# Refilling the expert weight slots in two halves, on semaphores that fire half-way through each product

## The chip, the cores and the metric

The kernel runs on one core of a Trainium2 chip. The metric is the device time of one execution in microseconds (us); lower is better. One core has five engines that run side by side and meet at semaphores: PE (TensorE, matrix products), DVE (VectorE), ACT (ScalarE), POOL (GpSimd) and SP (SyncE, which here only issues transfers). Transfers are carried out by 16 DMA engines that serve the core's queues.

## The reference

Two small transformer blocks follow each other on 256 tokens of width 1024. The first has two layers; each is a mixer (windowed attention beside a short convolution) and a mixture of 32 experts, from which every token takes two. The change touches the experts alone:

```python
N_EXPERT_GROUPS, EXPERTS_PER_GROUP, TOP_K, D_EXPERT = 4, 8, 2, 512

def expert_block(args):
    xb, e = args
    return (jax.nn.silu(xb @ w_gate[e]) * (xb @ w_up[e])) @ w_down[e]
...
y_assign = y_slots[dest] * g_sorted[:, None].astype(h.dtype)
y = jax.ops.segment_sum(y_assign, tok_sorted, num_segments=t)
```

w_gate and w_up of an expert are 1024 x 512 and its w_down 512 x 1024 numbers of 4 bytes, 2 MB (2,097,152 bytes) each. Both layers read all 32 experts, so an expert stage moves 96 weights of 2 MB.

## The kernel before

The stages run one after the other: mix0, moe0, mix1, moe1, final, and then the second block's feed-forward, pool and attention stages (ffn00, pool, ffn01, ffn10, nsa, ffn11). moe0 and moe1 are the expert stages.

**Pairs.** The 32 experts of a layer are taken as 16 pairs; each expert has room for 64 tokens (CAP), so a pair fills the 128 partitions. For one pair PE does, in this order: the gate products of both experts (`wide(4, ...)`, L1059, 32 matmuls), the up products (`wide(5, ...)`, L1059 again, 32 matmuls), the additions of the pair before into the output (`combine`, L1084), transposes (L1101, L1108), the gathering of the next pair's tokens (`gather`, L1046) and the down products (`down`, L1074, two column halves c of 16 matmuls). ACT takes the silu after the gate products, DVE multiplies by the up products.

**Slots and queue.** Weights live in ten slots of 16 KB in each of the 128 partitions: six in `ring`, four in `work`. The loads of a stage are numbered i = 0 to 95 in the order gate, gate, up, up, down, down of each pair, and load i goes to slot i modulo 10. All of them are issued by SP, in this order, on one queue (`fill`, L592, one `dma_start` each). Loads 0 to 9 go out as slots come free in the mixer before. Load i from 10 on waits until PE has used load i - 10 up: SP waits on `gate_done`, `up_done` or `down_done` of that load's pair. Since 10 modulo 6 is 4, a slot freed by gate weights takes down weights, one freed by up weights takes gate weights, and one freed by down weights takes up weights.

**What a load looks like.** `expert_src` gives every partition a run of 16 KB that lies together in HBM, and the slot takes it as one run too: gate and up weights as 8 rows of 512 numbers (2 KB), down weights as 4 rows of 1024 (4 KB). A load of a whole slot is therefore 128 runs of 16 KB.

**Signals.** PE adds to `gate_done` after the last gate product of a pair, to `up_done` after its last up product and to `down_done` after each column half. SP waits for both column halves (`signals`). The one exception is the first pair of a stage: its gate products add to `gate_done` after every quarter (FIRST = 4), and loads 10 and 11 go out as four quarters each of 512 KB, in runs of 4 KB (L616 to L619).

PE waits for a weight where it uses it (`loaded[r]`, 16 for each load). In the stages after the experts, weights of the mixer and of ffn00 come by the same queue, as rows of 512 numbers (2 KB) or 1024 numbers (4 KB): the ffn gate and up weights, as most of w_in, in runs of 2 KB, the ffn down weights in runs of 4 KB.

Of the kernel before, what the change touches and what calls it, by code (L numbers as in the profile page):

```python
# [17 lines left out]
KT = D // P  # L18
# [7 lines left out]
PAIRS = NE // 2  # L26
# [7 lines left out]
SLOTS = 10  # L34
SPARE = SLOTS - 1
FIRST = 4
HALF = 2048
# [93 lines left out]
def build(nc, a, out, stages):  # L131
    ctx = ExitStack()
    with ctx:
# [187 lines left out]
        M = expert_sems("moe", SLOTS)  # L321
# [206 lines left out]
        def _(sp):  # L528
            w = Follow()
# [38 lines left out]
            def pair_used(s, which):  # L568

                return {"gate": s.gate_done, "up": s.up_done, "down": s.down_done}[which]  # L570

            def signals(which):
                return 2 if which == "down" else 1
# [11 lines left out]
            def fill(l, i, pair, part=None):  # L585
                which, e = PAIR[i % 6]
                r, k = slot_order(l)[i % SLOTS], 4 if which == "down" else KT
                to, piece = slot_of(r, k), expert_src(l, 2 * pair + e, which)
                if part is not None:
                    rows_ = slice(part * k // FIRST, (part + 1) * k // FIRST)  # L590
                    to, piece = to[:, rows_, :], piece[:, rows_, :]
                sp.dma_start(to, piece).then_inc(M.loaded[r], 16)  # L592
# [6 lines left out]
            def moe_loads(l):  # L599
                order = slot_order(l)  # L600

                def refill(i, pair):

                    which, e = PAIR[(i - SLOTS) % 6]
                    if e == 0:
                        sp.wait_ge(pair_used(M, which), w.to(pair_used(M, which), signals(which)))
                    fill(l, i, pair)

                for i in range(1, SLOTS):
                    if order[i] < RING:  # L610
                        wait_free(order[i])
                    elif order[i] == RING:
                        sp.wait_ge(S.out_made, w.to(S.out_made, 7))
                        w.past(S.out_made)
                    fill(l, i, i // 6)
                for part in range(FIRST):  # L616
                    sp.wait_ge(M.gate_done, w.to(M.gate_done))
                    for i in (SLOTS, SLOTS + 1):
                        fill(l, i, i // 6, part)  # L619
                first = SLOTS + 2  # L620
                with sp.Fori(0, 2) as q:
                    w.enter(q, {M.gate_done: 5, M.up_done: 5, M.down_done: 10})
                    for i in range(first, first + 30):
                        refill(i, q * 5 + i // 6)
                    w.leave(2)
                for i in range(first + 60, 6 * PAIRS):
                    refill(i, i // 6)

                left = {"gate": 1, "up": 1, "down": 2}
                for i in range(6 * PAIRS - SLOTS, 6 * PAIRS):  # L630
                    which, e = PAIR[i % 6]
                    r = order[i % SLOTS]
                    if r < RING or (r == SPARE and l == 0):
                        counts = e == 0 or (which == "gate" and l == 1)
                        free[r] = (pair_used(M, which), left[which] if counts else 0, None)

            def more_loads(l):
                s = OV[l]
                sp.wait_ge(S.flag_ready, w.to(S.flag_ready))
                most = sp.value_load(flag[0:1, l:l + 1], min_val=0, max_val=SEQ)  # L640
                with sp.If(most > CAP):

                    sp.wait_ge(M.gate_done, w.after(M.gate_done, 1))
                    sp.wait_ge(M.up_done, w.after(M.up_done, 2))
                    sp.wait_ge(M.down_done, w.after(M.down_done, 4))
                    v = Follow()
                    pair_loads(l, s, 0, False, v)
                    with sp.Fori(1, MORE * PAIRS) as q:
                        v.enter(q, {s.gate_done: 1, s.up_done: 1, s.down_done: 2}, first=1)
                        pair_loads(l, s, (q % PAIRS) * 2, True, v)  # L650
                        v.leave(MORE * PAIRS - 1)

                    sp.wait_ge(s.gate_done, v.to(s.gate_done))
                    sp.wait_ge(s.up_done, v.to(s.up_done))
                    sp.wait_ge(s.down_done, v.to(s.down_done, 2))

            def mixer_loads(l):
# [4 lines left out]
                for j, (part, width, used, k) in enumerate(loads):  # L662
                    r = MIX_RAW[l][j % 3]
# [12 lines left out]
                if l:  # L676
                    w.past(M.up_done)
                    w.past(M.down_done, 2)
# [117 lines left out]
        def _(pe):  # L796
# [241 lines left out]
            def experts(s, f, passes, y_high, where, period, parts=1):  # L1038

                share = KT // parts  # L1040
                def gather():
# [8 lines left out]

                def wide(bank, slots, halves=False):

                    for r in slots:
                        pe.wait_ge(s.loaded[r], f.to(s.loaded[r], 16))
                    for k in range(KT):
                        if halves and k % 4 == 0:
                            pe.wait_ge(s.x_made, f.to(s.x_made))
                        for e in range(2):
                            last = pe.matmul(PS[e * CAP:(e + 1) * CAP, bank, :], xs[:, k, e * CAP:(e + 1) * CAP],  # L1059
                                             slot_of(slots[e], KT)[:, k, :], start=(k == 0), stop=(k == KT - 1))  # L1060
                        if halves and k % share == share - 1 and k < KT - 1:
                            last.then_inc(s.gate_done, 1)
                    return last

                def down(slots, last_pair):
                    hint = pe.mark_branch_hint_location() if last_pair and s is M else None
                    for r in slots:
                        pe.wait_ge(s.loaded[r], f.to(s.loaded[r], 16))
                    for c in range(2):
# [18 lines left out]
                def one_pair(p, last_pair=False):  # L1088

                    behind = p > 0  # L1090
                    slots = where(p)
                    wide(4, slots[0:2], halves=(p == 0)).then_inc(s.gate_done, 1)
                    if behind:
                        pe.wait_ge(s.marks_made, f.to(s.marks_made))
                    wide(5, slots[2:4]).then_inc(s.up_done, 1)
                    if behind:
# [16 lines left out]
                    pe.wait_ge(s.hT_made, f.to(s.hT_made))  # L1113
                    return down(slots[4:6], last_pair)

                pe.wait_ge(s.onehot, f.to(s.onehot))
                gather()
                one_pair(0)
                if parts > 1:
                    for r in where(1)[4:6]:  # L1120
                        f.past(s.loaded[r], 16 * (parts - 1))
                one_pair(1)
                each = {s.onehot: 1, s.x_made: 2, s.marks_made: 1, s.y_made: 2, s.h_made: 1, s.onehot_g: 1, s.hT_made: 1}
                per = {signal: n_ * period for signal, n_ in each.items()}
                for p in range(period):
                    for r in where(p):
                        per[s.loaded[r]] = per.get(s.loaded[r], 0) + 16
                rounds = (passes - 3) // period
# [15 lines left out]
            def moe(l):  # L1144
# [25 lines left out]
                order = slot_order(l)  # L1170
                past_more = experts(M, w, PAIRS, y_high[l], lambda p: [order[(6 * p + j) % SLOTS] for j in range(6)], 5, FIRST)
                pe.wait_ge(S.flag_ready, w.to(S.flag_ready))
# [422 lines left out]
        def _(act):  # L1595
# [188 lines left out]
            def experts(s, f, passes, y_high):  # L1784
                def take_x():

                    for b in range(2):
                        act.wait_ge(s.gathered, f.to(s.gathered))
                        copy(xs[:, 4 * b:4 * b + 4, :].rearrange("p k s -> p (k s)"), PS[:, 6 + b, :]).then_inc(s.x_made, 1)

                def one_pair(last_pair=False):

                    act.wait_ge(s.gate_done, f.to(s.gate_done))
                    act.activation(EB.sg, PS[:, 4, :], ACT.Silu).then_inc(s.silu_done, 1)
# [8 lines left out]

                if s is M:
                    f.past(s.gate_done, FIRST - 1)
                take_x()
                per = {s.gate_done: 1, s.gathered: 2, s.h_turned: 1, s.marks_made: 1, s.down_done: 2}
                with act.Fori(0, passes - 1) as p:
# [282 lines left out]
        def _(v):  # L2091
# [311 lines left out]

            def experts(s, f, passes, pos, gate, y_high):

                def one_pair(e, last_pair=False):
# [10 lines left out]
                    v.wait_ge(s.silu_done, f.to(s.silu_done))  # L2417
                    v.wait_ge(s.up_done, f.to(s.up_done))
                    v.tensor_tensor(EB.h, PS[:, 5, :], EB.sg, ALU.mult).then_inc(s.h_made, 1)  # L2419
# [8 lines left out]
                with v.Fori(0, passes - 1) as p:  # L2428
                    f.enter(p, {s.onehot: 1, s.onehot_g: 1, s.gathered: 2, s.silu_done: 1, s.up_done: 1, s.oh_turned: 1,
                                s.y_high: 2})  # L2430
                    one_pair(2 * p)
                    f.leave(passes - 1)
# [442 lines left out]
```

## Time and profile before

| what | before |
|---|---|
| time, median of 3 runs | 2091.48 us (2090.43 to 2098.28) |
| time of the profiled execution | 2096.5 us |
| its span, first to last instruction | 2094.7 us |
| mean granted TensorE clock | 0.992 |
| PE busy, share of the span | 98% |
| moved by DMA | 599.27 MB |

The profile is that of one execution, 1.8 us longer outside its span than inside and 5.0 us above the median of the timed runs. The trace gives the start, the length and the wait of every instruction, who ended that wait, and for any stretch of time the busy time of the engines, the granted clock, the busy share of the 16 DMA engines and the GB/s that they moved.

### The profile page before, as it was taken

Reading aid. Unit: us, or ns where it says so; the run is one execution under the profiler, and the core shown is the slowest. Engines: PE = TensorE matmul, PEld = TensorE weight load, DVE = VectorE, ACT = ScalarE, POOL = GpSimd, SP = SyncE. Lnnn points to the kernel's source line nnn. Section 1 sums busy time; section 2 is a strip of 40 time slices with the busy share of each in tenths; the row PEclk is TensorE's granted clock in tenths of the full one; section 3 lists DMA queues with packets and bytes.
Section 4 is the critical chain, followed back from the end, with each engine's and each line's share of the span. In section 5 each row is a group of like instructions: output and inputs, shape, how many; then the busy total and the mean of one; then the engine's idle time right before and its main releaser. Section 6 shows DMA issues by size and latency. Waiting matters only on the chain.

```text
span 2094.7 us, 29280 instructions
## 1 busy us (share of the span) xinstructions
PE 2042.7 (98%) x12366; PEld 1442.0 (69%) x12366; DVE 875.7 (42%) x1252; ACT 696.6 (33%) x980; POOL 29.3 (1%) x36
## 2 busy tenths in 40 slices
PE   8999999999999999999998999999999999999998
PEld 7854444434498544444445999899989997758998
DVE  5831111111277111111114656655575567455555
ACT  5521111111254111111113333533353345454333
POOL 1100000000000000000000001000000000000000
PEclk9999999999999999999999999999999999999999
DMA  8699999999947999999999552745366235604620
GB/s 288 235 376 428 427 428 428 429 428 428 413 165 301 376 428 429 426 429 429 427 428 402 207 201 71 282 180 201 108 244 235 92 139 171 242 1 164 239 100 20
DMA packets 119371, 599.27 MB, mean 286 GB/s; under 512 B 6651, under 2 KB 22267, under 8 KB 95212
## 3 DMA queue, kind: packets, MB, share of 16 engines
q1 hardware_dynamic: 116914, 592.01, 70.6%
q0 software_dynamic: 1952, 5.78, 0.8%
q8 instruction: 75, 1.23, 0.2%
q14 instruction: 20, 0.16, 0.0%
q10 hardware_dynamic: 410, 0.09, 0.0%
HBM read 596.81 MB, written 1.05 MB: 285 GB/s over the span
## 4 chain that ended last, share of the span: by engine, by line
PE 81%; DMA 12%; DVE 6%; ACT 1%; issue 0%; ACTq 0%; SPq 0%; DVEq 0%
PE PS L1238 22%; PE PS L1059 15%; PE PS L1252 9%; PE PS L1074 9%; DMA ring<-in_w_expert_up 7%; PE PS L1046 4%; DMA work<-in_w_expert_up 4%; PE PS L903 3%; PE PS L1084 2%; PE PS L955 2%; PE PS L1377 2%; PE PS L1264 2%; PE PS L1569 1%; PE PS L1195 1%; DVE ring_r L2198 1%; DMA ring<-in_nsa_cmp_wv 1%
## 5 line engine op out<-in xcount | busy, mean ns | idle before, releaser
L1601 ACT ACTIVATE split<-ring 128x2048 fp32r<-128x2048 f32 x132 | 253.1, 1920 | 402.7 <-PE PS L1238 268.8
L1059 PE MATMUL PS<-ring,xs 128*64 128x512 f32 x1216 | 366.7, 597 | 9.8 <-DMA ring<-in_w_expert_up 6.6
L2156 DVE TENSOR_TENSOR split<-ring,split 128x2048 fp32r<-128x2048 f32 x132 | 304.1, 2304 | 167.8 <-ACT split L1601 162.6
L1238 PE MATMUL PS<-hT_high,split 128*128 128x256 f32 x2560 | 329.2, 281 | 0.4 <-DVE split L2156 0.4
L1238 PEld LDWEIGHTS PS<-hT_high,split 128*128 128x128 f32 x2560 | 316.5, 189 | 3.4 <-DVE split L2156 0.6
L1059 PE MATMUL PS<-work,xs 128*64 128x512 f32 x832 | 285.0, 604 | 5.1 <-DMA work<-in_w_expert_up 4.1
L1059 PEld LDWEIGHTS PS<-ring,xs 128*64 128x64 f32 x1216 | 117.9, 138 | 185.3 <-issue 185.3
L1252 PE MATMUL PS<-split,ffn_hid 128*128 128x512 f32 x864 | 202.6, 390 | 0.0
L2419 DVE TENSOR_TENSOR work<-PS,work 128x512 f32<-128x512 f32 x32 | 22.1, 692 | 388.9 <-PE PS L1059 388.9
L1252 PEld LDWEIGHTS PS<-split,ffn_hid 128*128 128x128 f32 x864 | 159.8, 188 | 31.6
L1238 PE MATMUL PS<-hT_low,split 128*128 128x256 f32 x1280 | 178.4, 282 | 0.0
L1059 PEld LDWEIGHTS PS<-work,xs 128*64 128x64 f32 x832 | 91.2, 139 | 124.5 <-issue 124.2
L2425 DVE SCALAR_TENSOR_TENSOR y_low<-PS,work,y_high 128x512 fp32r<-128x512 f32 x64 | 48.1, 751 | 307.0 <-ACT y_high L1802 307.0
L1074 PE MATMUL PS<-ring,work 128*64 128x512 f32 x576 | 170.0, 596 | 0.0
L1238 PEld LDWEIGHTS PS<-hT_low,split 128*128 128x128 f32 x1280 | 163.6, 189 | 0.0
L1074 PE MATMUL PS<-work 128*64 128x512 f32 x448 | 141.7, 596 | 0.0
L1601 ACT ACTIVATE work<-PS 128x512 f32<-128x512 f32 (+2 forms) x81 | 43.2, 549 | 290.6 <-PE PS L1101 275.9
L1046 PE MATMUL PS<-work,hp 128*128 128x128 f32 x1024 | 119.7, 276 | 0.4 <-DVE work L2398 0.4
L1046 PEld LDWEIGHTS PS<-work,hp 128*128 128x128 f32 x1024 | 116.8, 192 | 1.3 <-issue 1.3
L1802 ACT ACTIVATE y_high<-PS,work 128x512 fp32r<-128x512 f32 x64 | 44.0, 687 | 186.2 <-PE PS L1074 186.2
L1074 PEld LDWEIGHTS PS<-ring,work 128*64 128x64 f32 x576 | 51.8, 137 | 74.2 <-issue 72.0
L1074 PEld LDWEIGHTS PS<-work 128*64 128x64 f32 x448 | 43.5, 137 | 57.4 <-issue 55.9
(331 smaller groups left out, 2139.7 us busy)
## 6 DMA issues: line engine op xcount, KB each, us to landing
ring<-in_w_expert_gate SPq DMA_DIRECT2D x38, 2048.0 KB, 25.8
ring<-in_w_expert_up SPq DMA_DIRECT2D x38, 2048.0 KB, 25.0
ring<-in_w_expert_down SPq DMA_DIRECT2D x34, 2048.0 KB, 27.9
work<-in_w_expert_gate SPq DMA_DIRECT2D x26, 2048.0 KB, 28.5
work<-in_w_expert_up SPq DMA_DIRECT2D x26, 2048.0 KB, 22.8
work<-in_w_expert_down SPq DMA_DIRECT2D x26, 2048.0 KB, 30.2
ring<-in_ffn_w_gate SPq DMA_DIRECT2D x20, 2048.0 KB, 9.0
ring<-in_ffn_w_up SPq DMA_DIRECT2D x20, 2048.0 KB, 8.6
```

The source lines that it names most:

```text
L903: last = pe.matmul(PS[:, bank, (c % 2) * SEQ:(c % 2 + 1) * SEQ], wv[:, k, c * P:(c + 1) * P], hx[:, k, :], start=(n_ == 0 and k == 0), sto ...
L955: last = pe.matmul(PS[:, bank + h, :], src[:, c, t * P:(t + 1) * P], wv[:, c, h * 512:(h + 1) * 512], start=(n_ == 0 and c == 0), stop=(n_ ...
L1046: last = pe.matmul(PS[:, 6 + b, (k % 4) * P:(k % 4 + 1) * P], hp[:, t, k * P:(k + 1) * P], EB.OH[:, t, :], start=(t == 0), stop=(t == 1))
L1059: last = pe.matmul(PS[e * CAP:(e + 1) * CAP, bank, :], xs[:, k, e * CAP:(e + 1) * CAP], slot_of(slots[e], KT)[:, k, :], start=(k == 0), st ...
L1074: last = pe.matmul(PS[e * CAP:(e + 1) * CAP, 6 + c, :], EB.hT[:, k, e * CAP:(e + 1) * CAP], slot_of(slots[e], 4)[:, k, c * 512:(c + 1) * 512],
L1084: last = pe.matmul(PS[:, 2 * t + c, :], marks[:, t * P:(t + 1) * P], y[:, c, :], start=(start and y is y_high), stop=False, skip_group_che ...
L1238: last = pe.matmul(PS[:, bank, ft * SEQ:(ft + 1) * SEQ], split_cols(b, kind, part)[:, k, ft * P:(ft + 1) * P], hx[:, k, :], start=(n_ == 0 ...
L1252: last = pe.matmul(PS[:, 2 * t + c, :], ffn_hid[:, b % 2, hpart, ft, t * P:(t + 1) * P], wv[:, ft, c * 512:(c + 1) * 512], start=(b == 0 a ...
L1601: return act.activation(o, i, ACT.Copy)
L1802: act.activation(y_high[:, c, :], PS[:, 6 + c, :], ACT.Copy, scale=EB.gs[:, 0:1]).then_inc(s.y_high, 1)
L2156: v.tensor_tensor(at[:, 1], src, at[:, 0], ALU.subtract).then_inc(S.w_low, 1)
L2425: v.scalar_tensor_tensor(y_low[:, c, :], PS[:, 6 + c, :], EB.gs[:, 0:1], y_high[:, c, :], ALU.mult, ALU.subtract).then_inc(s.y_made, 1)
```

## The change

All loads from number 10 on come as two halves of 1 MB. SP waits for the first half signal of the freed weights, issues the first half of both experts' loads, waits for the second signal and issues the second halves. To give those signals PE adds to `gate_done` and `up_done` after the fourth and the eighth row of every pair's products (`down_done` already had two). PE waits for 32 instead of 16 where a load came in halves; ACT and DVE wait for the second of the two signals, as they did for the only one. The quarters of the first pair are gone, and it is refilled in halves as all others are.

Which half of a slot is free after the first signal depends on what was in it. Gate and up products go through the rows in order, so the first four rows are free: half the partition's 16 KB run, 8 KB. Down products go by column halves, so what is free of each 4 KB row is its first 2 KB; the up weights that take this slot come with rows 0, 2, 4, 6 first and rows 1, 3, 5, 7 second (`slice(part, None, HALVES)`), each row 2 KB.

```diff
-FIRST = 4
+HALVES = 2
...
                 if part is not None:
-                    rows_ = slice(part * k // FIRST, (part + 1) * k // FIRST)
+                    freed = PAIR[(i - SLOTS) % 6][0]
+                    rows_ = slice(part, None, HALVES) if freed == "down" else \
+                        slice(part * k // HALVES, (part + 1) * k // HALVES)
                     to, piece = to[:, rows_, :], piece[:, rows_, :]
...
                 def refill(i, pair):
-                    which, e = PAIR[(i - SLOTS) % 6]
-                    if e == 0:
-                        sp.wait_ge(pair_used(M, which), w.to(pair_used(M, which), signals(which)))
-                    fill(l, i, pair)
+                    used = pair_used(M, PAIR[(i - SLOTS) % 6][0])
+                    for part in range(HALVES):
+                        sp.wait_ge(used, w.to(used))
+                        fill(l, i, pair, part)
+                        fill(l, i + 1, pair, part)
...
-                for part in range(FIRST):
-                    sp.wait_ge(M.gate_done, w.to(M.gate_done))
-                    for i in (SLOTS, SLOTS + 1):
-                        fill(l, i, i // 6, part)
...
+                def landed(slots, first):
+                    for j, r in enumerate(slots):
+                        pe.wait_ge(s.loaded[r], f.to(s.loaded[r], 16 * (1 if first + j < SLOTS else parts)))
...
-                        if halves and k % share == share - 1 and k < KT - 1:
-                            last.then_inc(s.gate_done, 1)
-                    return last
+                        if (k + 1) % (KT // parts) == 0:
+                            last.then_inc(s.gate_done if which == "gate" else s.up_done, 1)
```

Two places of SP's queue show it (`ring` and `work` are the slots, the shape is that of one load; ISA, REGISTER_ALU and branch rows belong to the loop). The first is the start of an expert stage. Before the change the last of the first ten loads was followed by quarters; two of the four quarter steps stand here.

```order
L592 DMA ring<-in_w_expert_up 128x4096 [waits y_done] x2
L592 DMA work<-in_w_expert_down 128x1024 [waits gate_done_moe]
L592 DMA ring<-in_w_expert_down 128x1024
L592 DMA work<-in_w_expert_down 128x1024 [waits gate_done_moe]
L592 DMA ring<-in_w_expert_down 128x1024
```

The same place after the change:

```order
L594 DMA ring<-in_w_expert_up 128x4096 [waits y_done] x2
L619 UNCONDITIONAL_BRANCH
L619 ISA
L594 ISA [waits gate_done_moe]
L594 DMA work<-in_w_expert_down 128x2048
L594 ISA
L594 DMA ring<-in_w_expert_down 128x2048
L608 REGISTER_ALU
L594 ISA [waits gate_done_moe]
L594 DMA work<-in_w_expert_down 128x2048
```

Four steps of 1024 numbers a partition became two of 2048, and the first waits for half of the gate products where it waited for a quarter. The second place is the steady state: one round of refills in the later pairs of a stage, before the change.

```order
L592 DMA ring<-in_w_expert_gate 128x4096 [waits up_done_moe]
L592 DMA work<-in_w_expert_gate 128x4096
L592 DMA work<-in_w_expert_up 128x4096 [waits down_done_moe]
L592 DMA work<-in_w_expert_up 128x4096
L592 DMA ring<-in_w_expert_down 128x4096 [waits gate_done_moe]
L592 DMA ring<-in_w_expert_down 128x4096
```

And the same round after it:

```order
L594 DMA ring<-in_w_expert_gate 128x2048 [waits up_done_moe]
L594 DMA work<-in_w_expert_gate 128x2048
L594 DMA ring<-in_w_expert_gate 128x2048 [waits up_done_moe]
L594 DMA work<-in_w_expert_gate 128x2048
L594 DMA work<-in_w_expert_up 128x4x512 [waits down_done_moe]
L594 DMA work<-in_w_expert_up 128x4x512
L594 DMA work<-in_w_expert_up 128x4x512 [waits down_done_moe]
L594 DMA work<-in_w_expert_up 128x4x512
L594 DMA ring<-in_w_expert_down 128x2048 [waits gate_done_moe]
L594 DMA ring<-in_w_expert_down 128x2048
```

Each load is two rows now: the gate and down weights one run of 2048 numbers (8 KB) a partition, the up weights four runs of 512 (2 KB). Twice as many of the rows wait; the order of the weights is the same.

## Rows read from the trace of the kernel before

**Rows 1.** The page: the span in 40 slices of 52.4 us, DMA share and GB/s.

```profile
DMA  8699999999947999999999552745366235604620
GB/s 288 235 376 428 427 428 428 429 428 428 413 165 301 376 428 429 426 429 429 427 428 402 207 201 71 282 180 201 108 244 235 92 139 171 242 1 164 239 100 20
```

**Rows 2.** Chain of waits, moe0, order of time: start us, us, what.

```profile
153.62 13.73 PE PS L1059 x64
...
180.73 13.73 PE PS L1059 x64
...
398.17 33.98 DMA ring<-in_w_expert_up
432.29 7.09 PE PS L1059 x32
...
511.90 38.66 DMA work<-in_w_expert_up
550.70 7.09 PE PS L1059 x32
...
560.58 7.09 PE PS L1074 x32
```

**Rows 3.** PE in order of time, moe0's up products: last column wait and releaser.

```profile
432.29 7.09 PE L1059 MATMUL PS<-ring,xs 128*64 128x512 f32 x32 [0.61 <-DMA ring<-in_w_expert_up]
...
461.66 8.79 PE L1059 MATMUL PS<-work,xs 128*64 128x512 f32 x32 [2.05 <-DMA work<-in_w_expert_up]
...
491.01 0.61 PE L1059 MATMUL PS<-work,xs 128*64 128x512 f32 x1 [0.33 <-DMA ring<-in_w_expert_up]
...
521.14 8.49 PE L1059 MATMUL PS<-ring,xs 128*64 128x512 f32 x32 [2.70 <-DMA ring<-in_w_expert_up]
```

**Rows 4.** Windows: stretch, us, busy of each engine, PEclk, DMA share, GB/s.

```profile
128.00:162.00 34.00, 33.11 (x172) 13.77 (x170) 3.85 (x9) 6.86 (x9) 0.00 (x0) 1.00 0.90 345
162.00:540.00 378.00, 372.32 (x1938) 174.18 (x1936) 51.41 (x120) 67.78 (x95) 0.00 (x0) 0.99 1.01 428
...
688.00:722.00 34.00, 33.11 (x174) 13.75 (x170) 3.92 (x10) 7.00 (x10) 0.00 (x0) 1.00 0.91 348
722.00:1100.00 378.00, 371.98 (x1942) 174.27 (x1940) 51.88 (x121) 68.10 (x95) 0.00 (x0) 1.00 1.01 428
1118.00:1128.00 10.00, 10.00 (x50) 4.42 (x48) 2.20 (x4) 1.28 (x2) 0.00 (x0) 1.00 1.04 383
1120.00:1122.00 2.00, 2.00 (x12) 1.64 (x12) 0.69 (x1) 0.31 (x1) 0.00 (x0) 1.00 1.03 376
1128.00:1136.00 8.00, 6.29 (x34) 3.42 (x30) 4.52 (x4) 5.71 (x8) 0.53 (x1) 1.00 1.04 402
```

**Rows 5.** SP's queue in order of time: start of moe0, end of moe1.

```profile
129.19 0.33 SPq L592 DMA_DIRECT2D work<-in_w_expert_down  x1
...
130.90 0.33 SPq L592 DMA_DIRECT2D work<-in_w_expert_down  x1
...
134.34 0.33 SPq L592 DMA_DIRECT2D work<-in_w_expert_down  x1
...
1088.86 0.39 SPq L546 DMA_DIRECT2D ring<-in_ffn_w_gate  x1
1102.24 12.70 SPq L546 DMA_DIRECT2D ring<-in_ffn_w_up  x1
1114.98 7.62 SPq L546 DMA_DIRECT2D ring<-in_ffn_w_down  x1
```

**Rows 6.** Windows as in group 4, two stretches at the start of moe0.

```profile
128.00:130.00 2.00, 2.00 (x12) 0.72 (x10) 0.00 (x0) 1.21 (x1) 0.00 (x0) 1.00 0.42 172
130.00:132.00 2.00, 2.00 (x13) 0.59 (x10) 0.00 (x0) 0.00 (x0) 0.00 (x0) 1.00 0.81 205
```

**Rows 7.** SP's waits, the largest of the expert stages: us, times, longest.

```profile
SPq L592 <- PE PS L1059: 389.4, 64, 20.6
SPq L592 <- PE PS L1074: 341.9, 28, 12.6
```

More of the change, by code:

```diff
@@ L615, in moe_loads @@
                     fill(l, i, i // 6)
-                for part in range(FIRST):
-                    sp.wait_ge(M.gate_done, w.to(M.gate_done))
-                    for i in (SLOTS, SLOTS + 1):
-                        fill(l, i, i // 6, part)
-                first = SLOTS + 2
                 with sp.Fori(0, 2) as q:
-                    w.enter(q, {M.gate_done: 5, M.up_done: 5, M.down_done: 10})
-                    for i in range(first, first + 30):
+                    w.enter(q, {M.gate_done: 10, M.up_done: 10, M.down_done: 10})
+                    for i in range(SLOTS, 4 * SLOTS, 2):
                         refill(i, q * 5 + i // 6)
                     w.leave(2)
-                for i in range(first + 60, 6 * PAIRS):
+                for i in range(7 * SLOTS, 6 * PAIRS, 2):
                     refill(i, i // 6)
-                left = {"gate": 1, "up": 1, "down": 2}
+                left = {"gate": 2, "up": 2, "down": 2}
                 for i in range(6 * PAIRS - SLOTS, 6 * PAIRS):
@@ L641, in more_loads @@
                 with sp.If(most > CAP):
-                    sp.wait_ge(M.gate_done, w.after(M.gate_done, 1))
-                    sp.wait_ge(M.up_done, w.after(M.up_done, 2))
+                    sp.wait_ge(M.gate_done, w.after(M.gate_done, 2))
+                    sp.wait_ge(M.up_done, w.after(M.up_done, 4))
                     sp.wait_ge(M.down_done, w.after(M.down_done, 4))
@@ L676, in mixer_loads @@
                 if l:
-                    w.past(M.up_done)
+                    w.past(M.up_done, 2)
                     w.past(M.down_done, 2)
@@ L1038, in experts @@
             def experts(s, f, passes, y_high, where, period, parts=1):
-                share = KT // parts
                 def gather():
@@ L1049, in gather, with wide @@
                         last.then_inc(s.gathered, 1)
-                def wide(bank, slots, halves=False):
-                    for r in slots:
-                        pe.wait_ge(s.loaded[r], f.to(s.loaded[r], 16))
+                def landed(slots, first):
+                    for j, r in enumerate(slots):
+                        pe.wait_ge(s.loaded[r], f.to(s.loaded[r], 16 * (1 if first + j < SLOTS else parts)))
+                def wide(bank, slots, which, pair):
+                    landed(slots, 6 * pair + (0 if which == "gate" else 2))
                     for k in range(KT):
-                        if halves and k % 4 == 0:
+                        if which == "gate" and pair == 0 and k % 4 == 0:
                             pe.wait_ge(s.x_made, f.to(s.x_made))
@@ L1060, in wide, with down @@
                                              slot_of(slots[e], KT)[:, k, :], start=(k == 0), stop=(k == KT - 1))
-                        if halves and k % share == share - 1 and k < KT - 1:
-                            last.then_inc(s.gate_done, 1)
-                    return last
-                def down(slots, last_pair):
+                        if (k + 1) % (KT // parts) == 0:
+                            last.then_inc(s.gate_done if which == "gate" else s.up_done, 1)
+                def down(slots, pair, last_pair):
                     hint = pe.mark_branch_hint_location() if last_pair and s is M else None
-                    for r in slots:
-                        pe.wait_ge(s.loaded[r], f.to(s.loaded[r], 16))
+                    landed(slots, 6 * pair + 4)
                     for c in range(2):
@@ L1091, in one_pair @@
                     slots = where(p)
-                    wide(4, slots[0:2], halves=(p == 0)).then_inc(s.gate_done, 1)
+                    wide(4, slots[0:2], "gate", p)
                     if behind:
                         pe.wait_ge(s.marks_made, f.to(s.marks_made))
-                    wide(5, slots[2:4]).then_inc(s.up_done, 1)
+                    wide(5, slots[2:4], "up", p)
                     if behind:
@@ L1113, in one_pair @@
                     pe.wait_ge(s.hT_made, f.to(s.hT_made))
-                    return down(slots[4:6], last_pair)
+                    return down(slots[4:6], p, last_pair)
                 pe.wait_ge(s.onehot, f.to(s.onehot))
@@ L1118, in experts @@
                 one_pair(0)
-                if parts > 1:
-                    for r in where(1)[4:6]:
-                        f.past(s.loaded[r], 16 * (parts - 1))
                 one_pair(1)
@@ L1126, in experts @@
                     for r in where(p):
-                        per[s.loaded[r]] = per.get(s.loaded[r], 0) + 16
+                        per[s.loaded[r]] = per.get(s.loaded[r], 0) + 16 * parts
                 rounds = (passes - 3) // period
@@ L1170, in moe @@
                 order = slot_order(l)
-                past_more = experts(M, w, PAIRS, y_high[l], lambda p: [order[(6 * p + j) % SLOTS] for j in range(6)], 5, FIRST)
+                past_more = experts(M, w, PAIRS, y_high[l], lambda p: [order[(6 * p + j) % SLOTS] for j in range(6)], 5, HALVES)
                 pe.wait_ge(S.flag_ready, w.to(S.flag_ready))
@@ L1789, in take_x @@
                         copy(xs[:, 4 * b:4 * b + 4, :].rearrange("p k s -> p (k s)"), PS[:, 6 + b, :]).then_inc(s.x_made, 1)
+                parts = HALVES if s is M else 1
                 def one_pair(last_pair=False):
-                    act.wait_ge(s.gate_done, f.to(s.gate_done))
+                    act.wait_ge(s.gate_done, f.to(s.gate_done, parts))
                     act.activation(EB.sg, PS[:, 4, :], ACT.Silu).then_inc(s.silu_done, 1)
@@ L1802, in one_pair @@
                         act.activation(y_high[:, c, :], PS[:, 6 + c, :], ACT.Copy, scale=EB.gs[:, 0:1]).then_inc(s.y_high, 1)
-                if s is M:
-                    f.past(s.gate_done, FIRST - 1)
                 take_x()
-                per = {s.gate_done: 1, s.gathered: 2, s.h_turned: 1, s.marks_made: 1, s.down_done: 2}
+                per = {s.gate_done: parts, s.gathered: 2, s.h_turned: 1, s.marks_made: 1, s.down_done: 2}
                 with act.Fori(0, passes - 1) as p:
@@ L2404, in experts @@
             def experts(s, f, passes, pos, gate, y_high):
+                parts = HALVES if s is M else 1
                 def one_pair(e, last_pair=False):
@@ L2417, in one_pair @@
                     v.wait_ge(s.silu_done, f.to(s.silu_done))
-                    v.wait_ge(s.up_done, f.to(s.up_done))
+                    v.wait_ge(s.up_done, f.to(s.up_done, parts))
                     v.tensor_tensor(EB.h, PS[:, 5, :], EB.sg, ALU.mult).then_inc(s.h_made, 1)
@@ L2428, in experts @@
                 with v.Fori(0, passes - 1) as p:
-                    f.enter(p, {s.onehot: 1, s.onehot_g: 1, s.gathered: 2, s.silu_done: 1, s.up_done: 1, s.oh_turned: 1,
+                    f.enter(p, {s.onehot: 1, s.onehot_g: 1, s.gathered: 2, s.silu_done: 1, s.up_done: parts, s.oh_turned: 1,
                                 s.y_high: 2})
```

## The prediction

> **What bounds the kernel now.** I looked first at the page's slices [rows 1]. Slices 3 to 9 and 13 to 20, the two expert stages, stand at 99% DMA share and 426 to 429 GB/s; so does nothing else for as long. I then asked the windows [rows 4]: 428 GB/s over 378 us in moe0 and again in moe1, with a hole at the start of each, 345 and 348 GB/s over 34 us.
>
> Whether transfers or PE set the end is read from the chain of waits [rows 2]. Early on it is all PE: the gate products of successive pairs start at 153.62 and 180.73, so PE needs 27.1 us a pair. Later the chain runs through the transfers of up weights: the up products of pair 11 start at 432.29, those of pair 15 at 550.70, 118.4 us for four pairs, 29.6 us each. A pair's weights are six loads of 2 MB, 12.58 MB, and at 428 GB/s that is 29.4 us. So the queue delivers 2.3 us a pair more slowly than PE consumes; PE lives on the ten slots filled ahead until pair 11 and is paced by the queue from there. PE's own rows show the waits, all before up products [rows 3]. At PE's pace pair 15's up products would start at 153.62 + 14 x 27.11 + 6.9 = 540.0, the 6.9 being half of its 13.73 us of gate and up products; they start at 550.70 [rows 2]. About 10.7 us a layer are the queue's, and every microsecond by which the last up weights land later or earlier passes to the end one for one.
>
> **The change part by part.** *The hole at the start.* The first loads are through at about 128.8 (172 GB/s for 2 us is 0.34 MB, 0.8 us of transfer), and the quarters, issued from 129.19 on, move from about 131.0 (205 GB/s is 0.96 us) [rows 5, 6]: 1.8 us from issue to flow. In all, 34 us at 345 instead of 428 GB/s cost 34 x (1 - 345/428) = 6.6 us in moe0 and 6.4 in moe1 [rows 4]. After the change nothing goes out at the first quarter; the first half is issued where the second quarter was, at 130.90, and flows from 132.7. So 3.9 us dry remain. After that I find no hole: 2 MB of first halves last 5 us, the second halves are issued at 134.3 [rows 5], the up slots release their first half 3.4 us earlier than now, and the down slots theirs, where the queue had run low. Gain: 6.5 - 3.9 = 2.6 us a layer, between nothing (the first wait eats it) and 6.5.
>
> *The runs.* Refilled up weights go from 16 KB to 2 KB runs, gate and down weights from 16 to 8 KB. The trace of before has a stretch of each neighbour with the queue full. At 1118 to 1128 the queue is at ffn00's gate and up weights, 2 KB runs, issued behind the last expert weights [rows 5]: 383 GB/s, at a DMA share of 1.04 [rows 4]. Most of 1128 to 1136 is ffn down weights in 4 KB runs: 402. The engines are as busy as at 428, so a run has a cost beside its bytes. For one of 16 engines, a 4 KB run takes 4096 x 16 / 402 = 163.0 ns and a 16 KB run 612.5 ns; on the line between them 8 KB take 312.8 ns, which is 419 GB/s (an estimate; between 402 and 428). Two loads are 4.194 MB: 9.80 us at 428, 10.01 at 419, 10.95 at 383. From load 10 to the last up weights there are 14 pairs of up loads, 14 of gate and 14 of down loads (the first of these stood in quarters; their old slowness is in the hole). So 14 x 1.15 + 28 x 0.21 = 16.1 + 5.9 = 22.0 us a layer.
> Bounds: 2 KB between 376, the lowest 2 us of that stretch, and 402, the row of the next longer run; 8 KB between 402 and 428 [rows 4]. Low, 14 x 0.63 = 8.8; high, 14 x 1.35 + 28 x 0.63 = 36.5. I take 383 because it is the same run length with the queue full.
> The Trainium skill (DMA: Bandwidth & Descriptors, section Why small descriptors are slow) gives about 3 cycles a packet beside one cycle for each 32 bytes, and works it out for 256 bytes. 
>
> *More transfers.* 86 loads a layer become 172. SP's issue of 0.33 us [rows 5] lies in its waits for PE, 731 us in all with the stretches up to 20.6 us long [rows 7]; uncovered it would be 86 x 0.33 = 28 us a layer. A load of an up pair waits 34 to 39 us from issue to landing [rows 2], so the queue holds more than a pair's worth and a transfer's own start lies under the one before: 428 GB/s with 2 MB loads leaves no room for a start. With three times as many runs in it the queue may fill, and SP is then held inside an issue, as at 1102.24 for 12.70 us [rows 5]; the rate there was that of the runs, and SP has nothing else to do in these stages. I cost both at nothing.
>
> *Signals and waits.* PE's extra additions ride on matmuls that are there, ACT and DVE wait for the same last product. Nothing.
>
> *What PE does meanwhile.* The queue's pair is then 10.95 + 2 x 10.01 = 30.97 us against PE's 27.1, so PE starts to wait about two pairs earlier, 3.9 us a pair. Up products after a wait of 2 us took 8.79 and 8.49 us instead of 7.09 [rows 3]; this fits into the 3.9, but for the last pair, where it may add 1.5 us in moe0. I leave that to the range. The last down weights will land 10.0 us after the last up weights, and down products start 560.58 - 550.70 = 9.9 us after them [rows 2]: level, as now.
>
> **The sum.** 22.0 - 2.6 = 19.4 us a layer, 39 us for two: 2096.5 + 39 = 2135.5 for an execution like the profiled one. That one stands 5.0 us over the median, so I predict 2091.5 + 39 = 2130 us (1.9% slower). From the bounds, (8.8 - 6.5) x 2 = 5 us and 36.5 x 2 = 73 us: 2096 to 2164.
>
> **The rivals.** 1. *Short runs cost little.* The 383 and 402 are then ffn00's own, whose rows lie far apart in HBM, while the expert's 2 KB runs lie in one 16 KB stretch. With 402 for 2 KB, 8 KB free and the start gain as above, (8.8 - 2.6) x 2 = 12: 2104; with all of the hole closed 2096. For it: no row has 2 KB runs of the expert weights. Against: the DMA share is full in these stretches, which points to a price per run, wherever the run lies. The price per packet in the Trainium skill (DMA: Bandwidth & Descriptors, Why small descriptors are slow), less the start gain, would be 4.6 us a layer and 2101 us, an estimate.
> 2. *Not slower: the runs are free and the hole closes.* The place is the first 34 us of each expert stage; 2.6 to 6.5 us a layer, 2078 to 2086. It decides if refilled up weights move at 420 GB/s or better and the others cost nothing (14 x (4.194/0.420 - 9.80) = 2.6 us). Every stretch of 2 KB runs speaks against it.
> 3. *8 KB cost as 4 KB do, and 2 KB the worst of their stretch.* 36.5 - 2.6 = 33.9 us a layer: 2159. For it: halves issued in turns for two slots may mix, and the line through two points is thin. Against: the price per run should fall with length.
>
> **How the numbers follow.** About 0.5% (10.5 us, 2081 to 2102) is what a measurement of this kernel can tell from no change. Main case 0.70 (2112 to 2150), rival 1 0.14, rival 2 0.04, rival 3 0.12. All of the main case and rival 3 are slower by more than 0.5%, and of rival 1 the larger part, 0.08; within 0.5% are the other 0.06 of it and 0.02 of rival 2, faster the other 0.02: 0.90, 0.08 and 0.02. The range is 2104 to 2154: it leaves out rival 2, part of rival 1, and the upper half of rival 3.
>
> **What would show it.** Right: 383 GB/s while up weights move and about 419 for the others, so a mean near 406 in the body of both expert stages at a full DMA share; up products of later pairs 31 us apart, with waits of 2 to 4 us on up weights from pair 9 on; no stretch under 400 GB/s after the first 5 us of the stage; last up weights of moe0 landing near 570 instead of 550.6. Wrong in size: another mean rate with the same picture. Wrong in kind: 428 GB/s in the body, or a DMA share that falls there (starts or SP's issues showing), or PE waiting for something other than weights.

## The result, and the profile after

| | before | after |
|---|---|---|
| time, median | 2091.03 us | 2127.20 us (2124.34 to 2129.50) |
| ratio | | 1.0159 (95% interval 1.0144 to 1.0174) |
| span of the profiled execution | 2094.7 us | 2127.3 us |
| last up products of moe0 / moe1 start at | 550.70 / 1111.41 | 566.15 / 1142.35 |

The kernel became slower, as forecast: 36 us by the medians, 33 by the ratio, 32.6 by the spans of the two profiled executions, where 39 were forecast. The first view is the page of the kernel after, which answers to [rows 1].

```profile
DMA  8699999999947999999999843564365345504620
GB/s 288 250 384 412 407 407 412 411 408 407 407 183 285 388 408 412 408 408 411 411 407 402 306 146 111 213 252 165 131 248 182 135 142 168 218 21 158 238 99 20
DMA packets 185421, 599.30 MB, mean 282 GB/s; under 512 B 9211, under 2 KB 24827, under 8 KB 153068
```

The DMA share is as full as it was, but it moves 407 to 412 GB/s where it moved 426 to 429. The bytes are the same. The packets under 8 KB went up by 57,856 (95,212 on the page of before). That is one packet for each run: the refilled up weights in runs of 2 KB are 56 loads of 1024 runs, 57,344; the 2,048 runs of 4 KB of the quarters are gone; and packets under 512 B, 16 for each further transfer, are 2,560 more. The windows say the same by stage, columns as in [rows 4]:

```profile
128.00:162.00 34.00, 33.11 (x174) 13.77 (x172) 3.84 (x9) 6.38 (x9) 0.00 (x0) 1.00 0.92 359
162.00:540.00 378.00, 356.60 (x1862) 166.31 (x1860) 49.92 (x117) 65.64 (x91) 0.00 (x0) 1.00 1.03 409
739.00:1100.00 361.00, 346.82 (x1792) 162.58 (x1790) 47.78 (x112) 63.06 (x88) 0.00 (x0) 0.99 1.03 410
154.00:162.00 8.00, 8.00 (x40) 2.62 (x38) 1.54 (x5) 1.76 (x2) 0.00 (x0) 1.00 1.05 388
168.00:178.00 10.00, 10.00 (x66) 6.50 (x67) 1.17 (x3) 2.48 (x4) 0.00 (x0) 1.00 1.01 419
```

The body stands at 409 and 410 (406 was forecast). The first up weights in 2 KB runs pass in 154 to 162, at 388; in 168 to 178, where gate and down weights in 8 KB runs pass, the queue moves 419. And PE, in order of time, shows who pays; these rows answer to [rows 3], the last column is the wait and its releaser. (A row of x1 is the first matmul of a pair whose two weights lie one in `ring` and one in `work`.)

```profile
350.95 0.61 PE L1060 MATMUL PS<-work,xs 128*64 128x512 f32 x1 [1.09 <-DMA ring<-in_w_expert_up]
381.63 7.09 PE L1060 MATMUL PS<-ring,xs 128*64 128x512 f32 x32 [3.36 <-DMA ring<-in_w_expert_up]
412.36 0.61 PE L1060 MATMUL PS<-ring,xs 128*64 128x512 f32 x1 [3.41 <-DMA work<-in_w_expert_up]
443.14 7.09 PE L1060 MATMUL PS<-ring,xs 128*64 128x512 f32 x32 [3.46 <-DMA ring<-in_w_expert_up]
473.78 7.09 PE L1060 MATMUL PS<-work,xs 128*64 128x512 f32 x32 [3.31 <-DMA work<-in_w_expert_up]
...
566.15 0.61 PE L1060 MATMUL PS<-ring,xs 128*64 128x512 f32 x1 [3.60 <-DMA work<-in_w_expert_up]
```

Every pair of moe0 from pair 8 on (they count from 0), and of moe1 from pair 9 on, starts its up products after a wait for up weights, and they come 30.7 us apart where they came 29.4 apart and PE alone would take 27.1. SP's queue at the start of moe0 answers to [rows 5]:

```profile
130.60 0.36 SPq L594 DMA_DIRECT2D work<-in_w_expert_down  x1
131.15 0.34 SPq L594 DMA_DIRECT2D ring<-in_w_expert_down  x1
133.99 0.33 SPq L594 DMA_DIRECT2D work<-in_w_expert_down  x1
...
137.44 0.33 SPq L594 DMA_DIRECT2D ring<-in_w_expert_gate  x1
...
149.73 4.84 SPq L594 DMA_DIRECT2D work<-in_w_expert_up  x4
156.60 4.24 SPq L594 DMA_DIRECT2D ring<-in_w_expert_down  x4
...
180.43 1.59 SPq L594 DMA_DIRECT2D work<-in_w_expert_up  x1
182.20 2.22 SPq L594 DMA_DIRECT2D ring<-in_w_expert_up  x1
...
531.69 11.21 SPq L594 DMA_DIRECT2D work<-in_w_expert_up  x1
```

The halves do go out early: those for the first gate slots at 130.60, those for the up slots at 137.44 instead of 141.38, those for the down slots at 149.73 instead of 153.66. The rows of x4 are four issues with the wait for the second half between them. From 180 on SP is held inside its issues, 1.6 and 2.2 us there and 11.2 us in one later, where one took 0.33 us: the queue is full.

### The profile page after: what moved, and what is told of

Same layout as the page of the kernel before. It is cut to its first block, busy times and chain, and to the rows that moved or that the text cites. A ratio compares the mean times of both kernels' runs of the same rounds, so it can differ in the third digit from the quotient of the medians.

```text
span 2127.3 us, 29600 instructions
## 1 busy us (share of the span) xinstructions
PE 2047.6 (96%) x12366; PEld 1446.8 (68%) x12366; DVE 875.5 (41%) x1252; ACT 696.8 (33%) x980; POOL 29.3 (1%) x36
## 3 DMA queue, kind: packets, MB, share of 16 engines
HBM read 596.81 MB, written 1.05 MB: 281 GB/s over the span
## 4 chain that ended last, share of the span: by engine, by line
PE 67%; SPq 23%; DVE 5%; DMA 3%; issue 1%; ACT 1%; ACTq 0%; DVEq 0%
SPq L594 23%; PE PS L1234 21%; PE PS L1248 9%; PE PS L1060 9%; PE PS L1073 5%; PE PS L1043 3%; PE PS L901 3%; PE PS L953 2%; PE PS L1373 2%; PE PS L1260 2%; PE PS L1565 1%; PE PS L1083 1%; PE PS L1191 1%; DMA work<-in_w_expert_down 1%; DMA work<-in_w_expert_up 1%
## 5 line engine op out<-in xcount | busy, mean ns | idle before, releaser
L1060 PE MATMUL PS<-ring,xs 128*64 128x512 f32 x1216 | 372.4, 603 | 31.8 <-DMA ring<-in_w_expert_up 19.1
```

## The experiments

The theory on trial was that the loss is the price of short runs, with a small gain from the early pieces at the start of each stage. Rivals were the number of transfers with its full queue, and the added signals and waits. The medians of the kernel before in the groups of runs lie between 2091.0 and 2094.4 us, so each time is read as the ratio to the kernel before in its own group, and the microseconds of loss or gain are that ratio times 2091. A rate "in the body" is that of the stretch from 162 to 540 us in moe0.

**Up weights whole again.** In the changed kernel, a round that refills down slots waits for both column halves and comes in 16 KB runs:

```diff
+                    if freed == "down":
+                        sp.wait_ge(used, w.to(used, 2))
+                        fill(l, i, pair)
+                        fill(l, i + 1, pair)
+                        return
                     for part in range(HALVES):
...
```

> The changed kernel, but the up weights come whole again (two transfers of 16 KB runs a round, after both column halves of the down products); gate and down weights stay in halves of 8 KB runs. Theory (the price is that of the short runs, mostly of the 2 KB ones): the queue moves 420 to 424 GB/s in the body, up products of late pairs are 29.6 to 29.9 us apart, and most of the loss is gone: 2095 to 2103. Rival (the price is that of the transfers, 144 a layer here where the changed kernel has 172 and the one before 86): only a third of the loss goes, 2113 to 2117.

Measured: 2102.14 us, ratio 1.0046 (1.0029 to 1.0063), some 9.6 us of loss out of 33. Most of it is gone with the 2 KB runs, although 144 of 172 transfers a layer remain: the rival's 2113 to 2117 is out. The body moves 423 GB/s and PE's up products there are 29.68 us apart, both in the forecast bands:

```profile
434.54 8.78 PE L1066 MATMUL PS<-ring,xs 128*64 128x512 f32 x32 [2.35 <-DMA ring<-in_w_expert_up]
464.22 7.09 PE L1066 MATMUL PS<-work,xs 128*64 128x512 f32 x32 [0.65 <-DMA work<-in_w_expert_up]
```

**2 KB runs alone, put into the kernel before.** Signals, gate and down loads and the moment of the issue are those of before:

```diff
+                if which == "up" and i >= SLOTS:
+                    for h in range(2):
+                        half, src = (v[:, h::2, :] for v in (to, piece))
+                        sp.dma_start(half, src).then_inc(M.loaded[r], 16)
+                    return
...
```

> The kernel before, but each refilled up load goes out as two transfers of every other row, runs of 2 KB, both after the slot is wholly free; signals, gate and down loads as before. Theory (short runs): 383 to 390 GB/s while up weights move, 13 to 16 us a layer, 2117 to 2123. Rival (transfers): 28 more of them a layer where the change adds 86, a third of its loss: 2103. Rival (the loss came from the halves' signals or the early issues): no change, 2091.

Measured: 2122.84 us, ratio 1.0143 (1.0126 to 1.0160). Nearly the whole loss, 29.9 us of 33, comes back without any issue earlier than before. The up products are 30.41 us apart:

```profile
441.16 7.09 PE L1064 MATMUL PS<-ring,xs 128*64 128x512 f32 x32 [3.08 <-DMA ring<-in_w_expert_up]
471.57 7.09 PE L1064 MATMUL PS<-work,xs 128*64 128x512 f32 x32 [3.06 <-DMA work<-in_w_expert_up]
```

**Twice the transfers, runs of 16 KB.** In the kernel before each refill from load 12 on becomes two transfers of 64 partitions:

```diff
+                if part is None and i >= SLOTS:
+                    for h in range(2):
+                        sp.dma_start(to[h:P:2], piece[h:P:2]).then_inc(M.loaded[r], 16)
+                    return
...
```

> The kernel before, but every refill from load 12 on goes out as two transfers of 1 MB, the even and the odd partitions, each in runs of 16 KB, both after the slot is wholly free. As many transfers as in the changed kernel, no short runs. Theory (short runs): no change, 2088 to 2095, 428 GB/s in the body. Rival (transfers, each with a start of its own): the whole loss, 2120 to 2130.

Measured: 2092.71 us, ratio 1.0001 (0.9991 to 1.0011). More transfers (176 a layer with the quarters, where the kernel before has 92 and the changed one 172) cost nothing that can be told, and the body stays at 428 GB/s:

```profile
162.00:540.00 378.00, 372.21 (x1942) 174.24 (x1940) 52.16 (x121) 68.10 (x95) 0.00 (x0) 1.00 1.01 428
```

**4 KB instead of 2 KB.** As the kernel with 2 KB runs, with pairs of rows:

```diff
-                        half, src = (v[:, h::2, :] for v in (to, piece))
+                        half, src = (v.rearrange("p (a b c) n -> p a b (c n)", b=2, c=2)[:, :, h, :] for v in (to, piece))
```

> The kernel before, with each refilled up load as two transfers of every other pair of rows, runs of 4 KB, both after the slot is wholly free: the same transfers as in the kernel with 2 KB runs, only the run length differs. Theory (a fixed price per run): 4 KB cost 0.63 us a pair of loads by the row of 402 GB/s, half of what 2 KB cost: about 15 us more than before, 2103 to 2110. Rival (only runs as short as 2 KB cost): 2092 to 2096. Rival (two interleaved passes over a slot cost, whatever the run): the 2122 of the 2 KB runs.

Measured: 2107.97 us, ratio 1.0066 (1.0051 to 1.0081), 13.8 us, a little under half of the 29.9 of the 2 KB runs, as the theory has it; both rivals are out. The up products are 29.82 us apart:

```profile
436.72 7.09 PE L1064 MATMUL PS<-ring,xs 128*64 128x512 f32 x32 [0.77 <-DMA ring<-in_w_expert_up]
466.54 7.09 PE L1064 MATMUL PS<-work,xs 128*64 128x512 f32 x32 [2.49 <-DMA work<-in_w_expert_up]
```

Together these give the price of a run. A pair's two up loads are 256 partition rows of 16 KB, 16 on each of 16 engines. Cut into 2 KB each engine handles 112 runs more, cut into 4 KB 48 more; gate and down loads in 8 KB halves are 32 more. Before, the up products came 29.37 us apart (461.66 - 432.29 in [rows 3]). So 2 KB: 1.04 us / 112 = 9.3 ns; 4 KB: 0.45 / 48 = 9.4 ns; 8 KB: 0.31 / 32 = 9.7 ns. Three lengths, one price for each further run, 9.3 to 9.7 ns. The packets of the traces bear it out from another side: their median time in moe0 is 613 ns for 16 KB (kernel before), 313 for 8 KB and 88 for 2 KB (changed kernel) and 162 for 4 KB (this one), so that eight of 2 KB take 704. Packets overlap a little (DMA share 1.05 in the stretch at 388 GB/s, 1.01 at 428); with that, 704 / 1.05 less 613 / 1.01 is 63.5 ns for 7 further runs, 9.1 each. A cut run is cut at both ends, in HBM and in the slot; no experiment tells at which end the price is paid.

**Halves for the first three rounds only.** The changed kernel and all its signals, but only loads 10 to 15 come in halves:

```diff
+                    if not split:
+                        sp.wait_ge(used, w.to(used, 2))
+                        fill(l, i, pair)
+                        fill(l, i + 1, pair)
+                        return
...
+                first = SLOTS + 6
+                for i in range(SLOTS, first, 2):
+                    refill(i, i // 6, True)
...
```

> The changed kernel with halves for the first three rounds of refills of a stage only (loads 10 to 15); later refills wait for both signals and come whole, in 16 KB runs. All signals stay. Theory (the halves fill the hole at the start and cost by their run length): the hole shrinks by 2 to 4 us a layer, one pair of up loads costs 1 us, 428 GB/s after it: 2083 to 2089. Rival (the signals or PE's waits cost something of their own): 2091 or more.

Measured: 2091.16 us, ratio 0.9995 (0.9985 to 1.0005). A miss: the time is that of before within what can be told. By itself this run can't tell a small gain with a small cost of the signals from neither; the next one has the signals without the halves.

**No early piece at all.** The same with `first = SLOTS`, so that the quarters of the first round are gone too.

> The changed kernel with all its signals, but every refill waits for both of them and comes whole, in 16 KB runs; no early piece at all. Theory (the early pieces of the first round are worth what the queue is dry without them): first refill issued at 134.3 instead of 129.2 or 130.9, so 3 to 5 us a layer more than with halves for three rounds, 2098 to 2103; the signals cost nothing. Rival (early pieces are worth nothing): 2091 to 2093.

Measured: 2095.44 us, ratio 1.0005 (0.9995 to 1.0014). All the signals without a single half cost about 1 us, and the interval holds zero. The theory on the early pieces missed again. Why, the windows show, first of the kernel before:

```profile
128.00:132.00 4.00, 4.00 (x22) 1.32 (x20) 0.00 (x0) 1.21 (x1) 0.00 (x0) 1.00 0.61 188
132.00:136.00 4.00, 4.00 (x22) 1.42 (x20) 0.00 (x0) 0.60 (x1) 0.00 (x0) 1.00 0.92 328
140.00:144.00 4.00, 3.11 (x23) 2.09 (x20) 1.45 (x3) 0.60 (x1) 0.00 (x0) 1.00 0.97 320
152.00:156.00 4.00, 4.00 (x20) 1.29 (x18) 1.39 (x5) 1.97 (x2) 0.00 (x0) 1.00 0.62 188
```

and of the one with no early piece:

```profile
128.00:132.00 4.00, 4.00 (x20) 1.29 (x18) 0.03 (x1) 1.30 (x2) 0.00 (x0) 1.00 0.21 84
132.00:136.00 4.00, 4.00 (x22) 1.34 (x20) 0.00 (x0) 0.60 (x1) 0.00 (x0) 1.00 0.32 61
140.00:144.00 4.00, 3.11 (x22) 1.99 (x19) 1.45 (x3) 0.60 (x1) 0.00 (x0) 1.00 1.02 438
152.00:156.00 4.00, 4.00 (x21) 1.29 (x18) 1.28 (x4) 1.97 (x2) 0.00 (x0) 1.00 1.06 446
128.00:162.00 34.00, 33.11 (x172) 13.75 (x170) 3.87 (x10) 6.95 (x10) 0.00 (x0) 1.00 0.81 335
```

Without quarters the queue is dry for one long stretch at the start and then never again; with them it is dry three times for less. Over 34 us it is 335 against 345 GB/s, 0.8 us of transfers. The queue serves early pieces early and waits for the next round all the same: what is lost is set by the one round that comes latest against what the queue has to move. In the kernel before that is the refill of the first down slots (188 GB/s in 152 to 156), in the one with no early piece it is the first refill. The two come to nearly the same loss.

**Quarters and halves together.** So I gave the kernel before, with its quarters, halves for the second and third round as well, and whole loads from then on:

```diff
-                first = SLOTS + 2
+                for used, i in ((M.up_done, SLOTS + 2), (M.down_done, SLOTS + 4)):
+                    for part in range(2):
+                        sp.wait_ge(used, w.to(used))
+                        fill(l, i, i // 6, part)
+                        fill(l, i + 1, i // 6, part)
+                first = SLOTS + 6
...
```

> The kernel before, with its quarters for the first round of refills, and halves for the second and third round alone (loads 12 to 15); everything later whole, in 16 KB runs. Theory (early pieces pay only where the queue is dry): the hole at 140 to 156 us goes, less 1.4 us for the short runs: 2 to 4 us a layer, 2085 to 2089. Rival (what fills the hole is lost again, since the queue is later held by something else): 2091 to 2093, as with halves for three rounds.

Measured: 2090.33 us, ratio 0.9986 (0.9977 to 0.9995): about 3 us faster than the kernel before, between 1 and 5. On the 2091 of the first runs that is 2088, inside the theory's 2085 to 2089. The interval meets that of the kernel with halves for three rounds, so which of the two is faster is not shown. The hole is smaller and later dry spells are gone:

```profile
128.00:132.00 4.00, 4.00 (x22) 1.41 (x20) 0.00 (x0) 0.00 (x0) 0.00 (x0) 1.00 0.83 281
132.00:136.00 4.00, 4.00 (x21) 1.29 (x18) 0.00 (x0) 0.60 (x1) 0.00 (x0) 1.00 0.92 311
152.00:156.00 4.00, 4.00 (x22) 1.41 (x20) 1.64 (x5) 1.97 (x2) 0.00 (x0) 1.00 1.04 393
128.00:162.00 34.00, 33.11 (x174) 13.83 (x172) 3.84 (x9) 5.64 (x8) 0.00 (x0) 1.00 0.99 379
162.00:540.00 378.00, 373.64 (x1952) 174.56 (x1950) 52.76 (x122) 68.78 (x96) 0.00 (x0) 1.00 1.01 428
```

The profiled execution of this kernel comes to moe0 earlier, before the change can act: its first gate product starts at 125.78, that of the kernel before at 127.21. Rows of the same window therefore lie 1.4 us apart in the stage. Taken over 34 us from each one's first gate product, the rates are these, the kernel before first and then quarters and halves:

```profile
127.21:161.21 34.00, 33.11 (x173) 13.86 (x174) 4.34 (x11) 7.52 (x10) 0.00 (x0) 1.00 0.91 346
125.78:159.78 34.00, 33.11 (x173) 13.83 (x174) 4.34 (x11) 7.52 (x10) 0.00 (x0) 1.00 0.99 378
```

**Stage by stage.** The same care is needed for the stages' lengths. From the first gate product of a stage to the start of its last up products, in the one profiled execution of each kernel, in us:

| kernel | moe0 | moe1 |
|---|---|---|
| before | 423.49 | 424.04 |
| changed | 439.43 | 439.28 |
| 2 KB runs alone | 438.68 | 438.56 |
| 4 KB runs alone | 431.27 | 431.61 |
| up weights whole, others in 8 KB halves | 427.69 | 427.94 |
| twice the transfers | 423.63 | 423.90 |
| halves for three rounds | 421.94 | 422.87 |
| no early piece | 423.96 | 424.62 |
| quarters and halves | 421.75 | 422.62 |

So the two kernels with all three rounds early gain 1.2 to 1.7 us a stage on the kernel before, and the quarters alone some 0.5. What comes behind the start of moe1's last up products took 980.5 us (halves for three rounds), 983.9 (quarters and halves), 978.9 (no early piece) and 983.3 (before), with the same code, so a gain of 2 to 3 us can drown in it. Part of the difference is those up products themselves, 7.09 us in the first and the third and 8.78 and 8.61 in the others. The rest goes with the granted clock (third column from the end) of a stretch that lies 660 to 720 us behind the start of those products. The rows stand in the order of the times above:

```profile
1767.00:1827.00 60.00, 56.41 (x407) 45.30 (x406) 25.62 (x66) 27.12 (x91) 0.00 (x0) 0.94 0.61 227
1767.00:1827.00 60.00, 56.30 (x387) 45.92 (x385) 24.41 (x65) 23.61 (x75) 0.00 (x0) 0.91 0.63 231
1771.00:1831.00 60.00, 56.38 (x417) 44.72 (x416) 26.86 (x68) 27.98 (x93) 0.00 (x0) 0.97 0.62 229
1771.00:1831.00 60.00, 56.39 (x393) 45.44 (x393) 24.34 (x65) 24.17 (x79) 0.00 (x0) 0.91 0.64 236
```

A mean of 0.91 is a stretch that is partly at 1.2 in place of 2.4 GHz; PE was busy for 56.3 to 56.4 of the 60 us in all four. Why the clock fell more often in some executions than in others is not shown, nor that the timed runs differ for the same reason.

## Why the prediction was right, point by point

**What bounds the stages: right.** The queue paces PE, and each microsecond passes on: last up products 15.45 us later in moe0 and 30.94 in moe1, span 32.6 longer. Two figures of the pages were misread without consequence: slice 13 is at 376 GB/s, so the second stage is slices 14 to 20, and the page's digits say 90% or more, not 99%.

**The runs: right in kind, too large in size.** I gave the 2 KB runs 16.1 us a layer and the 8 KB runs 5.9, 22.0 together. The spacing of up products grew by 1.35 us a pair in the changed kernel, 18.9 for 14 pairs. The kernel with 2 KB runs alone lost 15.2 us in moe0 and 14.5 in moe1, the one with 8 KB halves alone, which has its first two rounds early too, 4.2 and 3.9 (the table above). For 2 KB the row of the feed-forward stage was close (383 there, 388 in the changed kernel). The 8 KB price came from a line through 402 GB/s for 4 KB runs; in that stretch 1.2 of 3.2 MB moved in 2 KB runs. From the experiment's 0.45 us a pair of loads 4 KB runs are worth 4.194 / (9.80 + 0.45) = 409 GB/s, and 8 KB 4.194 / (9.80 + 0.155) = 421. The 8 KB term was mis-sized by a third (0.21 us a pair of loads where 0.155 was measured), for reading a mixed stretch as a pure one.

**The hole at the start: right in size and place.** 2.6 us a layer were forecast. The spacing makes 18.9 us a layer, the changed kernel lost 15.9 in moe0 and 15.2 in moe1, so 3 to 4 came back. In the changed kernel the queue is dry for some 4.2 us (57, 57 and 270 GB/s in the 2 us windows from 128 to 134), where 3.9 were forecast, and then at 414 to 434 until 152. What I had wrong was my picture of early pieces in the experiments, where I let each pay for itself: having no early piece cost 2.0 and 1.8 us a layer against halves for three rounds, not 3 to 5.

**Transfers, SP's issues, signals, waits: right.** Twice the transfers cost nothing (1.0001), all signals without the halves cost nothing that can be told (1.0005). The refills of a pair are 3072 runs where they were 768, four times as many and not three, and the queue did fill. SP held in its issues did not slow it: with 2 KB runs in the kernel before it is held 22 us inside two issues, and the rate is that of the runs (414 GB/s in the body at a DMA share of 1.02, the price above).

```profile
316.31 22.02 SPq L595 DMA_DIRECT2D ring<-in_w_expert_up  x2
```

**PE meanwhile: right in part.** Waits of 3.3 to 3.6 us a pair came in moe0 from pair 9 on, as forecast, with 1.09 at pair 8; in moe1, from pair 9, they are 1.7 to 3.7. Some up products after such waits took 7.09 us, some 8.5 to 8.8; where moe1 had the latter the granted clock fell (mean 0.66 in 1018 to 1023, behind a wait of 3.3 us). Between pairs that had no consequence, since the queue sets the pace. Behind the last pair of moe1 it had: 9.99 us against 8.61 before, most of what the span grew beyond the 30.94.

**The signs.** The mean rate (409 against 406), the spacing (30.7 against 31) and 388 and 419 GB/s against 383 and 419 came as said. One sign failed: no stretch under 400 GB/s after the first 5 us. The 2 KB runs themselves move at 386 to 389, which the 383 beside that sign already said, and 152 to 154 stood at 351.

**Rivals.** Cheap short runs and free runs are refuted by the kernel with 2 KB runs alone; the third, 8 KB at the price of 4 KB, by the 8 KB halves.

The Trainium skill's about 3 cycles a packet (DMA: Bandwidth & Descriptors, section Why small descriptors are slow) would be some 3.5 ns at the 850 MHz that the same page gives for the fabric (section Specifications), an estimate; the 32 bytes of metadata that it adds for each operation, one beat of 32 bytes, would make it 4.7. The runs here showed 9.3 to 9.7 ns for each further run.

## What to carry to other kernels

Where a queue is full from end to end, issuing earlier gains nothing, and every cut of a contiguous run costs: count the runs that a finer refill makes before counting the wait it saves. Early pieces belong only to those first rounds in which the queue really runs dry, and they pay only if the round that comes latest against the queue comes earlier too. And a rate read from a neighbouring stage is a good price for a row that isn't there yet, if the stretch holds one kind of transfer.

## What was not expected of the hardware

The price of a run is the same for 2, 4 and 8 KB within the precision here, 9.3 to 9.7 ns on each of the 16 DMA engines, so that even halves of 8 KB cost 9.6 us in this kernel. And SP can be held 22 us inside two issues, with short runs in the queue, while the transfers lose nothing that can be seen by it.
